# A two-block network on one core: layer norm's sum on VectorE, and eight up tiles ahead of their norm's root

### What is the reference?

```python
def layernorm(x, g, b):
    xf = x.astype(jnp.float32)
    mu = jnp.mean(xf, axis=-1, keepdims=True)
    var = jnp.mean(jnp.square(xf - mu), axis=-1, keepdims=True)
    y = (xf - mu) * lax.rsqrt(var + LN_EPS) * g.astype(jnp.float32) + b.astype(jnp.float32)
...
    u = va * jax.nn.sigmoid(vg)
    u = depthwise_conv(u, p["conv_w"], p["conv_b"], CONV_PAD)
    return jax.nn.silu(layernorm(u, p["ln_g"], p["ln_b"]))
```

```python
        x = x + mod[:, 2, None] * mix_x
        h2 = modulate_2(rmsnorm_2(x, g_ffn[l]), mod[:, 3, None], mod[:, 4, None])
        x = x + mod[:, 5, None] * swiglu(h2, w_up[l], w_down[l])
```

### Which lines change?

It has two parts.

**The layer norm's sum.** A function add_conv(t) on VectorE adds slice t of conv to a running sum, conv_sum. It is called seven times between the steps of the recurrence; the last call stands behind the low halves of gb 0 to 2. TensorE waits for the last add and makes one matmul of conv_sum against ones in place of eight.

**The up tiles.** While the tiles of wo come, ScalarE and VectorE make a high and a low part of scale * x (xb), without the root; two more columns of each slice hold the shift. TensorE multiplies the eight tiles ua 0, ub 0 to ua 3, ub 3 by these, 258 columns wide, and runs the two matmuls of the squares behind ua 0. The fillers go. VectorE's with_root copies column 256 of the result (the shift's part) and multiplies the other 256 by the reciprocal root; the shift's part is added as the bias of ScalarE's silu and in VectorE's product. The modulation of x to h3 moves into the same loop, some steps in each of its four rounds (H3_STEPS). From ua 4 on the tiles use h3 as before. In the loop of wo VectorE looks two tiles ahead for low halves, not four, and the eight dot products move from pairs 2 to 9 to pairs 4 to 11.

```diff
+H3_STEPS = ((0, 1, 2), (3, 4, 5), (6, 7, 8), (9,))
...
-            stats(px[0], lambda k: conv[:, k, :], 0, ln_sq)
+            pe.wait_ge(conv_added, 1)
+            pe.matmul(px[0][:, 0:T], ones, conv_sum[:], start=True, stop=True).then_inc(stat_done, 1)
             stats(px[1], lambda k: lnsq[:, k, :], 0, ln_sq)
...
-            keep_busy(4)
-            two_chunks(px[0], sq4, 7, 5 * KT)
-            keep_busy(14)
             h3 = (lambda k: h3_hi[:, k, :], lambda k: h3_lo[:, k, :])
-            side_by_side([("ua", 0), ("ub", 0), ("ua", 1), ("ub", 1)], *h3, (h_ready, 3 * KT))
-            for t in range(2, FT):
-                thirds("ua", t, *h3)
+            xb = (lambda k: xb_hi[:, k, :], lambda k: xb_lo[:, k, :])
+            for t in range(4):
+                thirds("ua", t, *xb, TS, (xb_ready, 1) if t == 0 else None)
+                if t == 0:
+                    two_chunks(px[0], sq4, 7, 5 * KT)
+                thirds("ub", t, *xb, TS)
+            for t in range(4, FT):
+                thirds("ua", t, *h3, ready=(h_ready, 3 * KT) if t == 4 else None)
                 thirds("ub", t, *h3)
...
             for t in range(KT):
                 done("wo", t)
+                emptied(act, "wo", t)
+                act.activation(xb_hi[:, t, 0:T], x[:, t, :], ACT.Identity, scale=sc3[:, t:t + 1]).then_inc(xb_rounded, 1)
                 squares("wo", t, sq4)
             root_of_mean(9, v4[:, 0, :], px[0])
...
+            for t in range(4):
+                highs("ub", t + 1)
+                emptied(act, "ua", t)
+                act.activation(sa[:, t, :], first3[:, 2 * t, :], ACT.Silu, bias=sums3[:, 2 * t:2 * t + 1]).then_inc(first_out, 1)
+                for n in H3_STEPS[t]:
+                    if n < KT:
+                        h3_high(n)
...
+            def add_conv(t):
+
+                emptied(v, "cv", t)
+                S.sync()
+                a = tt_(conv_sum[:], conv[:, 0, :] if t == 1 else conv_sum[:], conv[:, t, :], ALU.add)
+                if t == KT - 1:
+                    a.then_inc(conv_added, 1)
+                else:
+                    S.do(a)
...
             lows("vg", 5)
+            add_conv(1)
             lru_root(1, ("va", 6))
...
             lows("va", 7)
+            add_conv(2)
             lru_scan(1)
             gated(6)
             lows("vg", 7)
+            add_conv(3)
             mod_tiles(3, 1, 2, 2)
...
             mod_tiles(4, 1, 2, 2)
+            add_conv(4)
             lru_scan(2)
+            add_conv(5)
             lows("ga", 3)
...
             lows("ga", 7)
+            add_conv(6)
             lru_scan(3)
             lows("gb", 2)
+            add_conv(7)
             mod_tiles(5, 1, 2, 2)
...
             for t in range(KT):
                 add_to_x("wo", t, gate2)
-            lows("ub", 1)
+                if t < KT - 1:
+                    ahead("wo", t, 2)
+                emptied(v, "wo", t)
+                v.wait_ge(xb_rounded, t + 2)
+                v.scalar_tensor_tensor(out=xb_lo[:, t, 0:T], in0=x[:, t, :], scalar=sc3[:, t:t + 1],
+                                       in1=xb_hi[:, t, 0:T].bitcast(F32), op0=ALU.mult, op1=ALU.subtract).then_inc(xb_ready, 1)
+            lows("ub", 0)
             rstd(10, v4[:, 0, :], v4[:, 1, :])
-            modulate(3 * KT, x, v4[:, 1, :], sc3, sh3, t4, h3_hi, h3_lo)
-            lows("ub", 2)
-            for t in range(FT):
+
+            def with_root(name, t, n):
+
+                v.wait_ge(tile_done, TILE[(name, t)] + 1)
+                S.do(v.tensor_copy(sums3[:, n:n + 1], psum_of(name, t)[:, T:T + 1]))
+                S.sync()
+                v.tensor_tensor(first3[:, n, :], psum_of(name, t)[:, 0:T], v4[:, 1, :], ALU.mult).then_inc(free_of(name, t), 1)
+
+            for t in range(4):
+                lows("ua", t + 1)
+                with_root("ua", t, 2 * t)
+                modulate(3 * KT, x, v4[:, 1, :], sc3, sh3, t4, h3_hi, h3_lo, H3_STEPS[t])
+                lows("ub", t + 1)
+                with_root("ub", t, 2 * t + 1)
+                emptied(v, "ub", t)
+                v.wait_ge(first_out, t + 1)
+                S.do(v.scalar_tensor_tensor(out=ff[:, t, :], in0=first3[:, 2 * t + 1, :], scalar=sums3[:, 2 * t + 1:2 * t + 2],
+                                            in1=sa[:, t, :], op0=ALU.add, op1=ALU.mult))
+                S.sync()
+                S.do(v.tensor_copy(ff_hi[:, t, :], ff[:, t, :]))
+                S.sync()
+                v.tensor_tensor(ff_lo[:, t, :], ff[:, t, :], ff_hi[:, t, :].bitcast(F32), ALU.subtract).then_inc(ff_ready, 1)
+            for t in range(4, FT):
...
-                if 2 <= t < 10:
-                    mod_tiles(18 + (t - 2) // 4, 0, (t - 2) % 4, 1)
+                if t < 12:
+                    mod_tiles(18 + (t - 4) // 4, 0, t % 4, 1)
```

More of the change, by code:

```diff
@@ L215, in build @@
         lnsq = at("lnsq", W + 16, [KT, T])
+        conv_sum = at("conv_sum", W + 112.25, [T])
         lnt = at("lnt", W + 32, [5, T])
@@ L292, in build @@
         v4 = at("v4", W + 76, [2, T])
+        TS = T + 2
+        xb_hi, xb_lo = at("xb_hi", W + 104.25, [KT, TS], F32R), at("xb_lo", W + 40.125, [KT, TS], F32R)
+        first3 = at("first3", W + 86, [8, T])
         sa = at("sa", W + 78, [4, T])
@@ L360, in build @@
         ln_sq, ln_norm, ln_silu = sem("ln_sq"), sem("ln_norm"), sem("ln_silu")
+        conv_added = sem("conv_added")
         dve_step = sem("dve_step")
@@ L364, in build @@
         xg_ready = sem("xg_ready")
+        xb_rounded, xb_ready, first_out = sem("xb_rounded"), sem("xb_ready"), sem("first_out")
         modA = columns(2 * KT).rearrange("p (k w) -> p k w", w=2)
@@ L377, in build @@
         sc1, gate1 = columns(KT), columns(KT)
+        sums3 = columns(8)
         shift1 = columns(KT)
@@ L1339, in _, with h3_high @@
             root_table()
+            act.activation(xb_hi[:, :, T:TS], sh3.rearrange("p (k a) -> p k a", a=1).to_broadcast([P, KT, 2]), ACT.Copy) \
+               .then_inc(xb_rounded, 1)
             for t in range(KT):
                 done("wo", t)
+                emptied(act, "wo", t)
+                act.activation(xb_hi[:, t, 0:T], x[:, t, :], ACT.Identity, scale=sc3[:, t:t + 1]).then_inc(xb_rounded, 1)
                 squares("wo", t, sq4)
             root_of_mean(9, v4[:, 0, :], px[0])
-            shifted(3 * KT, h3_hi, t4, sh3)
-            highs("ub", 2)
-            for t in range(FT):
[L1347 to L1352, removed]
+            def h3_high(k):
+                act.wait_ge(pre_ready, 3 * KT + k + 1)
+                act.activation(h3_hi[:, k, :], t4[:, k, :], ACT.Identity, bias=sh3[:, k:k + 1]).then_inc(act_hi, 1)
+            for t in range(4):
[6 more added lines that the diff above has]
+            for t in range(4, FT):
+                done("ua", t)
+                act.wait_ge(ff_ready, t - 3)
                 act.activation(sa[:, t % 4, :], psum_of("ua", t)[:, 0:T], ACT.Silu).then_inc(free_of("ua", t), 1)
@@ L1387, in tt_, with modulate @@
                 return v.tensor_tensor(o, a, b, op)
-            def modulate(count, src, rstd, scale, shift, tmp, hi, lo):
-                for s in range(KT + 2):
+            def modulate(count, src, rstd, scale, shift, tmp, hi, lo, steps=range(KT + 2)):
+                for s in steps:
                     if s < KT:
@@ L1691, in add_to_x @@
             def add_to_x(name, t, gate):
-                if t < KT - 1 or name == "ob":
+                if name != "wo" and (t < KT - 1 or name == "ob"):
                     ahead(name, t)
@@ L2103, in _ @@
             v.wait_ge(x3_ready, KT)
+            v.wait_ge(xb_rounded, 1)
+            v.tensor_tensor(xb_lo[:, :, T:TS], sh3.rearrange("p (k a) -> p k a", a=1).to_broadcast([P, KT, 2]),
+                            xb_hi[:, :, T:TS].bitcast(F32), ALU.subtract).then_inc(xb_ready, 1)
             for t in range(KT):
                 add_to_x("wo", t, gate2)
-            lows("ub", 1)
-            rstd(10, v4[:, 0, :], v4[:, 1, :])
-            modulate(3 * KT, x, v4[:, 1, :], sc3, sh3, t4, h3_hi, h3_lo)
-            lows("ub", 2)
-            for t in range(FT):
+                if t < KT - 1:
[5 more added lines that the diff above has]
+            lows("ub", 0)
+            rstd(10, v4[:, 0, :], v4[:, 1, :])
+            def with_root(name, t, n):
[17 more added lines that the diff above has]
+                v.tensor_tensor(ff_lo[:, t, :], ff[:, t, :], ff_hi[:, t, :].bitcast(F32), ALU.subtract).then_inc(ff_ready, 1)
+            for t in range(4, FT):
                 ahead("ua", t)
```

### Where does the old version spend its time?

The page is one execution under the profiler, slowest core; times in us unless marked ns, Lnnn a source line. Parts: engine busy times, 40 slices in busy tenths (PEclk is TensorE's granted clock), DMA queues, the critical chain, the costliest instruction groups (busy, mean ns, idle before and its releaser), DMA issues.

```text
span 908.5 us, 17445 instructions
## 1 busy us (share of the span) xinstructions
PE 889.2 (98%) x7172; PEld 834.4 (92%) x7172; DVE 700.0 (77%) x1008; ACT 500.7 (55%) x718; POOL 142.5 (16%) x254
## 2 busy tenths in 40 slices
PE   8999999999999999999999999999999999999996
PEld 7788776689999999989999999999999999999995
DVE  5689667989897999978579975797985688656553
ACT  5384888897744455325554474574444444444441
POOL 0003874800021002300211100300001000000000
PEclk9999999999999999999999999999999999999999
DMA  9946987885675777866628844555565386666661
GB/s 365 385 142 219 310 266 227 271 281 178 210 275 198 254 266 262 292 216 190 183 84 319 283 139 140 192 153 180 172 183 171 123 267 209 183 182 178 202 202 54
DMA packets 55294, 195.44 MB, mean 215 GB/s; under 512 B 7856, under 2 KB 7984, under 8 KB 53808
## 3 DMA queue, kind: packets, MB, share of 16 engines
q1 hardware_dynamic: 39600, 147.73, 50.6%
q0 software_dynamic: 15616, 46.61, 14.9%
HBM read 188.60 MB, written 1.05 MB: 209 GB/s over the span
## 4 chain that ended last, share of the span: by engine, by line
PE 76%; DVE 11%; ACT 5%; DMA 4%; issue 3%; SPq 0%; DVEq 0%; ACTq 0%
PE ps L575 22%; PE ps L577 21%; PE ps L576 21%; PE ps L736 3%; DVE w_lo L1373 3%; DMA raw<-in_stream 2%; PE px L654 2%; DMA m<-in_mod_w 2%; PE ps L665 2%; ACT w_hi L958 1%; DVE win L1387 1%; PE px L841 1%; DVE dump L1744 1%; PE px L816 1%; ACT la L1078 1%
## 5 line engine op out<-in xcount | busy, mean ns | idle before, releaser
L1373 DVE TENSOR_TENSOR w_lo<-raw,w_hi 128x1024 fp32r<-128x1024 f32 x232 | 280.5, 1226 | 103.7 <-ACT w_hi L958 103.1
L958 ACT ACTIVATE w_hi<-raw 128x1024 fp32r<-128x1024 f32 x232 | 243.2, 1056 | 116.1 <-DMA raw<-in_stream 116.0
L575 PE MATMUL ps<-h_hi,w_hi 128*128 128x256 f32 (+1 forms) x928 | 273.9, 295 | 7.1 <-DVE w_lo L1373 2.8
L576 PE MATMUL ps<-h_lo,w_hi 128*128 128x256 f32 (+1 forms) x928 | 269.5, 290 | 0.0
L577 PE MATMUL ps<-h_hi,w_lo 128*128 128x256 f32 (+1 forms) x928 | 269.3, 290 | 0.0
L575 PEld LDWEIGHTS ps<-h_hi,w_hi 128*128 128x128 f32 x928 | 177.6, 191 | 17.6 <-issue 6.4
L576 PEld LDWEIGHTS ps<-h_lo,w_hi 128*128 128x128 f32 x928 | 177.7, 191 | 3.6 <-issue 1.2
L577 PEld LDWEIGHTS ps<-h_hi,w_lo 128*128 128x128 f32 x928 | 177.7, 191 | 2.6
L452 POOL DMA_DIRECT2D modw<-in_mod_w x80 | 42.8, 537 | 384.7 <-DVE modw L1407 242.7
L575 PE MATMUL ps<-h2o_hi,w_hi 128*128 128x256 f32 x352 | 101.5, 288 | 0.0
L577 PE MATMUL ps<-h2o_hi,w_lo 128*128 128x256 f32 x352 | 99.6, 283 | 0.0
(11 more groups left out here) (336 smaller groups left out, 1759.5 us busy)
## 6 DMA issues: line engine op xcount, KB each, us to landing
raw<-in_stream SPq DMA_DIRECT2D x252, 512.0 KB, 4.0
modw<-in_mod_w POOLq DMA_DIRECT2D x80, 512.0 KB, 5.8
m<-in_mod_w SPq DMA_DIRECT2D x8, 1024.0 KB, 19.4
shifts<-upad POOLq DMA_DIRECT2D x128, 35.5 KB, 4.9
c_row<-in_c_rows SPq DMA_DIRECT2D x3, 512.0 KB, 6.3
ctxT<-in_ctxT SPq DMA_DIRECT2D x1, 1024.0 KB, 5.2
x<-in_xT SPq DMA_DIRECT2D x1, 1024.0 KB, 7.2
ctx2T<-in_ctx2T SPq DMA_DIRECT2D x1, 1024.0 KB, 6.6
```

Source lines behind the costliest of these rows:

```text
L575: pe.matmul(o, wh, hi, start=start, stop=False)
L576: pe.matmul(o, wh, lo, start=False, stop=False)
L958: act.activation(w_hi[split[0] % HI_RING][:], raw[n % RING][:], ACT.Copy).then_inc(w_hi_ready, 1)
L1373: v.tensor_tensor(w_lo[n % RING][:], raw[n % RING][:], w_hi[split[0] % HI_RING][:].bitcast(F32), ALU.subtract).then_inc(w_lo_ready, 1)
```

### How long did it take before?

| | |
|---|---|
| median of 3 runs | 910.2 us (910.13 to 910.39) |
| the profiled execution | 910.26 us, its span 908.5 us |
| mean granted clock of TensorE | 0.998 |
| TensorE busy | 889.2 us, 98% |
| VectorE busy | 700.0 us, 77% |
| ScalarE busy | 500.7 us, 55% |
| GpSimd busy | 142.5 us, 16% |
| HBM read | 188.60 MB, 209 GB/s over the span |

### What was expected?

The prediction took TensorE's own instruction stream to bound the kernel. It summed 910.3 + 2.6 (layer norm's sum) + 1.9 (clock) - 1.9 (up tiles) = 912.9 us, range 910.0 to 915.0.

### What happened to the run time?

New time over old: 1.0039, so close to no change.

The median after is 914.38 us (913.29 to 917.14, 7 runs), before 910.2 us (909.83 to 912.42, 7 runs). The ratio is 1.0039, with a 95% interval of 1.0022 to 1.0057: the change makes the kernel slower, by 3.5 us of 910 by the ratio and by 4.2 by the medians, and the whole interval lies above the 0.2% that can be told from nothing. (One run of the kernel before, among those that stand beside the later experiments, took 1234.16 us at a mean granted clock of 0.654; it was in a slower state and is left out of all figures.) The profiled execution after has 913.73 us and a span of 911.9, against 910.26 and 908.5 before.

The account below looks back on a forecast made before the run.

Parts of the forecast that it names:

- The wait in A: Layer norm of the convolution: TensorE idles 5.9 us for the seventh add, ending at 211.2; its sums start at 211.25.
- A: Layer norm of the convolution, sum moved to VectorE: costs 2.6 us, bounds 2.1 and 5.2, without the clock's share.
- The shift of TensorE ahead of it: Ahead of the layer norm's sum: ga 7 ends 1.1 us later, by add 2 and the low half of ga 2.
- add 2: VectorE's second add, ahead of the second scan where VectorE has no gap: makes TensorE 0.45 us later at vg 7.
- The clock: In TensorE's hole before the layer norm's nine matmuls, the granted clock falls: costs 1.9 us, bounds 0 and 3.8.
- The rival of the standing clock: In the layer norm's hole the clock is held, or full at the first matmul: 911.0 us; chance 0.20.
- The bank of gb 2: Layer norm stretch: bank free near 231.1, TensorE comes at 232.35, so gb 6 no longer waits; it waited 1.54 us.
- Place B: Norm ahead of the feed-forward, up tiles started before the root: gains 1.9 us, not 5.0; VectorE takes 3.1 back.
- VectorE eats all of B: Rival at the feed-forward norm: dearer evictions or a wait on ScalarE's Silu leave no gain, 914.8 us; chance 0.13.
- keeps up: Rival at the feed-forward norm: VectorE's low halves come on time, gain 5.0 us, total 907.9 us; chance 0.06.
- Add 1: VectorE's first add falls in an idle time of 5.2 us ahead of a wait for ScalarE and costs nothing.

Follow-up runs that it names:

- a_alone: The kernel before with only the layer norm's sum changed (seven adds on VectorE), up tiles as before; 920.92 us, ratio 1.0097.
- fillers_in_hole: The changed kernel plus 26 unread matmuls against ones on TensorE ahead of its wait for the seventh add; 912.43 us, ratio 1.0024.
- two_lows_earlier: The changed kernel, seventh add ahead of the last scan, wo loop three tiles ahead, low halves of ua 1 and ub 1 before the reciprocal; 908.92 us, ratio 0.9968.
- one_low_earlier: The changed kernel with the seventh add ahead of the last scan and the low half of ua 1 made before the reciprocal; 910.36 us, ratio 0.9989.

### Why was the prediction right, point by point?

Forecast 912.9 us in 910.0 to 915.0, slower the likeliest; measured 914.38, in the range but nearer its upper end, the profiled execution 913.73. The mechanism was right in both places; what missed is some sizes and the time ahead of a. To compare times with the prediction's, 0.82 us (a's shift) is taken off the times after.

- **The wait in A** was right. The seventh add ends at 211.92 - 0.82 = 211.10, forecast 211.2; the sum starts at 212.07 - 0.82 = 211.25, forecast 211.25. The hole is 6.29 us, forecast 5.9, since ga 7 ends earlier than thought: 0.7 us later than before, not 1.1.
- **The shift of TensorE ahead of it** was smaller than forecast: 0.7 us for 1.1. The start-to-start gap ahead of vg 7 grows by 0.34 us, near the 0.45 forecast for add 2. The rest of the 1.1 was put down to the low half of ga 2, with no sum of its own; the wait for it (182.98 before, 184.46 after) grows from 0.84 to 1.16 us, by 0.32. It changes nothing, as the hole takes it in.
- **The clock** fell, as forecast, between 208 and 209, and cost 5.44 - 9 x 0.42 = 1.66 us; the term was 1.9 with bounds 0 and 3.8. The rule that spoke against the change, that the slow clock is the default and only activity releases it (the Trainium skill, TensorE: Matmul & The Clock Gate, "What's actually happening"), agrees with these rows, and with the fillers, which hold the clock at 1.00 where a_alone has 0.50. The rival of the standing clock falls. The 1.9 us were the middle of two bounds and not worked out, so that it came within 0.3 of the cost is luck.
- **The bank of gb 2** was right. ScalarE takes it out at 233.17, gb 6 can't come before 217.51 + 17.3 = 234.8, and there is no wait for a bank in gb:

```profile
233.17 0.37 ACT L1061 ACTIVATE gb<-ps 128x256 f32<-128x256 f32 x1
```

  The 1.5 us that were idle before are given back, which is why nine slow matmuls and a 6.29 us hole in place of sixteen cost 4.24 us in the stage and not 5.85, the delay of gb 0 (217.51 - 0.82 - 210.84). Forecast 2.6 + 1.9 = 4.5.
- **Place B** was right in mechanism and size: 1.71 us, forecast 1.9. Reckoned from c, ua 1 starts at 28.49 us (forecast 710.05 - 681.52 = 28.53), ub 2 at 38.73 (38.73), ub 3 at 45.34 (45.23), ua 4 at 48.33 (48.18). The waits that the timeline marks are 0.72, 0.90 and 0.50 us, but it counts idle time from the end of a result, and the next matmul would have started before that. By starts, less the usual 0.12 between two matmuls, ua 1, ub 1, ub 2 and ub 3 come 0.89, 0.23, 1.06 and 0.66 us late, 2.8 in sum, forecast 0.9, 0.4, 1.1 and 0.7, in sum 3.1. The sum from the reciprocal to the end of ua 4's low half was 22.8 us, forecast 22.5; the two evictions' rows were nearly right (0.15 for the column, forecast 0.22). The rivals in which VectorE eats all of B or keeps up fall both.
- **What no step of the forecast had** is the 0.82 us up to a. Without it the parts give 910.26 + 4.24 + 0.12 - 1.71 = 912.91. That this is the forecast to the hundredth is luck: A and its clock came 0.26 us cheaper, B brought 0.19 less, 0.12 came from between b and c, and the first of these stages varies by more than a microsecond with the same code. Add 1 isn't its cause: it stands in an idle time of VectorE, as forecast, which is 5.89 us long after. The median after lies 1.5 us above that sum, and seven runs don't say how much of this is the variation ahead of a.

Not tried: place B with the modulation spread over other rounds, and A with fewer fillers than 26.

### What carries over to other kernels?

Work taken off the bounding engine is worth nothing where it lands behind other work on an engine that the first one then waits for: write out that engine's order up to the handover, and time the handover, before counting instructions. The hole that the handover made on TensorE was paid for again by the clock, 1.7 us on nine matmuls, so look at the granted clock behind every hole of that size. Where one instruction of a helper engine is what the bound waits for, moving that one into an idle time ahead of it brought back its whole duration (1.13 us for each low half), and the best place for it is a wait that the helper has anyway.

### What did the runs show of the hardware that was not expected?

- **Executions differ by up to 6.5 us ahead of a, with the same code there but for add 1.** VectorE's dot products of the modulation wait for the transfer of their weights. The timelines of VectorE, after and then a_alone, at the same instruction:

```profile
97.92 1.23 DVE L1429 SCALAR_TENSOR_TENSOR modw<-modw,c_row 128x1024 f32<-128x1024 f32 x1 [5.64 <-DMA modw<-in_mod_w]
```

```profile
100.50 1.23 DVE L1410 SCALAR_TENSOR_TENSOR modw<-modw,c_row 128x1024 f32<-128x1024 f32 x1 [8.12 <-DMA modw<-in_mod_w]
```

  In the profile before it starts at 97.09 after 4.61 us of idling, 0.83 us earlier than after. A second such wait follows, for the next transfer, and the low halves stand behind both in VectorE's queue, so TensorE then waits for one: 0.96 us at 103.94 after, 2.93 at 106.01 in a_alone, none before. VectorE's two idle times together order the ten profiles nearly as a does: 5.3 to 6.6 us in the four with a at 145.3 to 145.7, 7.7 to 8.2 in the four at 146.2 to 147.1, 9.6 in a_alone and fillers_in_hole (150.90 and 151.78). Why the transfers are late was not tested.
- **In the two latest of these the clock fell as well.** TensorE's timeline and two stretches of a_alone:

```profile
106.01 0.39 PE L577 MATMUL ps<-h_hi,w_hi 128*128 128x256 f32 x1 [2.93 <-DVE w_lo L1376]
```

```profile
108.00:109.00 1.00, 1.00 (x6) 1.00 (x6) 1.00 (x2) 0.97 (x2) 1.00 (x3) 0.50 1.04 409
111.00:112.00 1.00, 1.00 (x10) 1.00 (x10) 1.00 (x3) 0.99 (x2) 1.00 (x4) 1.00 0.95 188
```

  TensorE had waited 2.93 us and was at work again when the clock fell to 0.50. The next matmuls up to the convolution's (106.01 to 113.44) take 7.43 us, where before's (103.12 to 109.07) take 5.95: 1.48 us. The 5.52 us that a_alone is late at a are 3.0 of wait, 1.5 of clock and 1.15 of a longer wait for upad, less 0.1 at the start. The same wait doesn't always bring it: two_lows_earlier reads 0.50 from 224 to 227 behind a wait of 1.92 us for the low half of gb 4, and one_low_earlier, with a wait of 1.92 us for the same tile, reads 1.00.
- **The clock came back in the middle of the nine matmuls.** In the kernel after it is 0.50 from 209 to 215 and full in 216 to 217, with work from 212.07; so it cost 1.66 us, not the 3.8 of nine matmuls at half speed.
- **Matmuls that nobody reads made the bounding engine faster.** Behind the 26 fillers the nine matmuls took 1.74 us less, and the stage 0.91: TensorE's time in the hole was free, its clock was not.
